# The odd layer of a two-layer encoder: normalisation moved behind the input projection, and the scan's input map put ahead of the output projection

**Trace summary.** One profiled execution on the slowest core, in us unless ns is written; L12 is line 12 of the kernel. 1 busy time (PEld: TensorE's weight loads), 2 busy tenths in 40 slices (PEclk: granted clock), 3 DMA queues, 4 the chain that ended last, 5 costly groups with the idle time before them and its releaser, 6 DMA issues.

```text
span 3570.9 us, 49478 instructions; the slowest of 8 cores (3527.4 to 3570.9 us)
## 1 busy us (share of the span) xinstructions
PE 3228.9 (90%) x17255; PEld 1595.6 (45%) x17255; DVE 1397.5 (39%) x2358; ACT 1161.1 (33%) x2281; POOL 441.6 (12%) x355
## 2 busy tenths in 40 slices
PE   2427999979999999999999889899999999999998
PEld 2213555544444444444444546554444444444443
DVE  2604454545642122221222667766632322223222
ACT  1234565545531211122112234365522232223221
POOL 2013011110000000000001123230001111101100
PEclk9758999989999999999999889899999999999999
DMA  7781333247753111011112545558570111011100
GB/s 143 147 215 33 93 87 101 81 124 180 193 138 81 36 48 48 18 36 42 48 48 87 153 127 166 183 175 215 154 183 1 48 48 48 1 48 48 48 10 39
DMA packets 149136, 331.94 MB, mean 93 GB/s; under 512 B 82464, under 2 KB 82720, under 8 KB 141600
## 3 DMA queue, kind: packets, MB, share of 16 engines
q1 hardware_dynamic: 141120, 252.72, 22.1%
q0 software_dynamic: 7776, 76.06, 11.4%
HBM read 256.91 MB, written 115.87 MB: 104 GB/s over the span
## 4 chain that ended last, share of the span: by engine, by line
PE 75%; DMA 9%; ACT 5%; SPq 3%; issue 3%; DVE 3%; POOL 1%; ACTq 0%; DVEq 0%; POOLq 0%
PE ps L588 68%; DMA scr_m<-stg 2%; PE ps L729 2%; ACT sq L964 1%; SPq L273 1%; POOL xC L511 1%; DMA mask<-c_mask 1%; ACT bsh L1105 1%; DMA xA<-scr_res 1%; SPq L267 1%; PE ps L561 1%; PE ps L912 1%; DMA scr_vw<-stg 1%; DVE xn L1275 1%; PE ps L783 1%
## 5 line engine op out<-in xcount | busy, mean ns | idle before, releaser
L588 PE MATMUL ps<-xn,wgu 128*128 128x512 bf16 x5632 | 1227.7, 380 | 10.4 <-ACT scr L1195 7.0
L588 PEld LDWEIGHTS ps<-xn,wgu 128*128 128x128 bf16 x5632 | 551.7, 98 | 680.1 <-issue 18.8
L1195 ACT ACTIVATE scr<-ps 128x512 f32<-128x512 f32 x352 | 210.0, 597 | 1339.7 <-PE ps L588 1339.0
L1583 DVE TENSOR_TENSOR hid<-scr,ps 128x512 bf16<-128x512 f32 x352 | 242.0, 688 | 954.5 <-PE ps L588 655.3
L588 PE MATMUL ps<-hid,wdn 128*128 128x512 bf16 x2816 | 612.5, 380 | 0.0
L588 PEld LDWEIGHTS ps<-hid,wdn 128*128 128x128 bf16 x2816 | 276.0, 98 | 332.5 <-issue 1.6
L588 PE MATMUL ps<-xn,l_wi 128*128 128x512 bf16 x1024 | 245.5, 397 | 21.3 <-DVE xn L1275 13.5
L588 PE MATMUL ps<-cpt,cvw 128*128 128x512 bf16 x1024 | 230.5, 385 | 5.7 <-ACT cpt L1169 5.7
L588 PE MATMUL ps<-cm,xn 128*128 128x512 bf16 x1024 | 223.9, 379 | 0.0
L1282 DVE TENSOR_TENSOR xA<-xA,ps 128x512 f32<-128x512 f32 x136 | 92.3, 686 | 322.1 <-PE ps L588 321.7
L580 POOL TENSOR_TENSOR rstd<-sq 128x512 f32<-128x512 bf16 x23 | 26.5, 1154 | 1466.6 <-ACT sq L964 1466.6
(11 more groups left out here) (264 smaller groups left out, 2995.9 us busy)
## 6 DMA issues: line engine op xcount, KB each, us to landing
xA<-scr_res SPq DMA_DIRECT2D x68, 512.0 KB, 6.4
xB<-scr_res SPq DMA_DIRECT2D x68, 512.0 KB, 6.6
scr_res<-xA SPq DMA_DIRECT2D x52, 512.0 KB, 4.3
scr_res<-xC SPq DMA_DIRECT2D x52, 512.0 KB, 4.9
scr_res<-xB SPq DMA_DIRECT2D x48, 512.0 KB, 3.3
xC<-scr_res SPq DMA_DIRECT2D x48, 512.0 KB, 6.9
wgu<-ffn_gu POOLq DMA_DIRECT2D x22, 1024.0 KB, 12.0
wdn<-ffn_dn POOLq DMA_DIRECT2D x8, 1408.0 KB, 29.5
```

Of the source, the lines that this page charges most:

```text
L588: i = pe.matmul(pb, lhs(k), rhs(k), start=k == 0, stop=k == n - 1)
L1195: a.activation(self.scr[:, hc % 2, :], self.bank_of(("ga", li, u, hc)), AF.Silu).then_inc(A.up(("ev", "ga", li, u, hc)))
L1583: v.tensor_tensor(self.hid[:, hc, :], self.scr[:, hc % 2, :], self.bank_of(("up", li, u, hc)), ALU.mult).then_inc(V.up(("hid", li, u, hc)))
```

**Starting point.**

| what | value |
|---|---|
| time, median of 3 runs (lowest, highest) | 3681.94 us (3569.88, 3725.1) |
| span of the profiled execution, slowest core | 3570.9 us (cores 3527.4 to 3570.9) |
| busy on that core: PE, DVE, ACT, POOL | 3228.9, 1397.5, 1161.1, 441.6 us |
| chain that ended last, share of PE | 75% |
| landing of a DMA scr_res<-xC, xC<-scr_res (median) | 4.9 us, 6.9 us |
| PE busy in 1950 to 2400 us, in nine stretches of 50 us | 45.4, 38.8, 38.0, 45.8, 47.2, 47.2, 46.5, 38.0, 48.8 us |
| granted clock in the same stretches | 0.86, 0.86, 0.76, 0.86, 0.90, 0.90, 0.85, 0.84, 1.00 |
| one pass over a 128x512 f32 tile: ACT L964, DVE L1644, POOL L511 | 0.62, 0.69, 1.64 us |

**Task.**

```python
def s5_layer(u, ...):                      # u: (batch, seq, 512), 32 groups of 16 channels, 64 complex states each
    bu = einsum(u_group, B_bar)            # complex input map
    x = associative_scan(x_t = a * x_{t-1} + bu_t)
    return real(einsum(x, C)) + d_skip * u

hn = rmsnorm(x, o_norm)
u = hn @ o_w_in                            # 1024 -> 512
y = s5_layer(u, ...)
o = gelu(y) @ o_w_out                      # 512 -> 2048
x = x + o[..., :1024] * sigmoid(o[..., 1024:])
```

**Patch.** The gain is applied to x on ScalarE (`act_scaled`), TensorE projects that without waiting for the norm, and VectorE multiplies by `rstd` when it moves `u` out of PSUM (`dve_u`), which also puts `u` in an order in which the two halves of a chunk are contiguous; GELU puts the order back. The squares of the tiles are added up on GpSimd (`pool_presum`), with one matmul instead of eight. The carry of the scan lies in a 65th column of each of 16 rows, and so in the scan itself, instead of small operations on `s5v`. TensorE's order becomes y(i), bu(i+2), out(i-1), u(i+3), with out(i-1) in banks 0 to 3 while tiles follow; SyncE's becomes unshuffle(i), store of the residual i-1, load of the residual i, send_u(i+3), load of x. The tables are made one column longer in the setup (not shown); in `act_rstd` the wait for the normalisation of the tile before becomes one for its `dve_u`.

```diff
-PRE = [(ps, i) for ps in ("F0", "F1") for i in range(1, NT)] + [("L1", 0)] + [("FN", i) for i in range(NT)]
+PRE = [(ps, i) for ps in ("F0", "F1") for i in range(1, NT)] + [("L1", i) for i in range(NT)] + [("FN", i) for i in range(NT)]
...
             self.unshuffle(sp, self.gy, self.gys, self.gy_in, i)
-            if 0 < i and i + 3 < NT:
+            if i > 0:
+                self.store_r(sp, i - 1)
+                self.load_r(sp, i)
+            if i + 3 < NT:
                 self.send_u(sp, i + 3)
-            if i + 3 < NT:
                 nxt = ("L1", i + 5) if i + 5 < NT else ("C1", i + 5 - NT)
                 self.load_x(sp, nxt[0], nxt[1], ("L1", i + 3))
             if i + 1 == NT:
                 self.load_x(sp, "C1", 2, None)
-            for c in range(4):
...
+        self.store_r(sp, NT - 1)
+
+    def store_r(self, sp, i):
+        G = self.G
+        for c in range(4):
+            sp.wait_ge(G.s, G["x", i, 2 * c + 1])
+            sp.dma_start(out=self.res_d[i][:, 2 * c:2 * c + 2, :], in_=self.xC[:, 2 * c:2 * c + 2, :]).then_inc(self.rst[c].up(("L1", i), 16), 16)
     def send_u(self, sp, i):
-        P, A = self.P, self.A
-        sp.wait_ge(A.s, A["ev", "u", i, 3])
+        P, V = self.P, self.V
+        sp.wait_ge(V.s, V["ev", "u", i, 3])
         if i >= 3:
             sp.wait_ge(P.s, P["y", i - 3, 3])
         self.shuffle(sp, self.ush[i % 3], self.u16, self.ush_in[i % 3], i)
...
+        self.pool_presum(g, ("L1", 3))
         for i in range(NT):
+            if i > 0:
+                self.pool_resid(g, i - 1)
+            if i + 4 < NT:
+                self.pool_presum(g, ("L1", i + 4))
             if i == NT - 3:
                 g.wait_ge(P.s, P["bu", NT - 1])
                 g.dma_start(out=self.ca[1][0][:], in_=self.m_d[1]).then_inc(self.cm_in.up(1, 16), 16)
             if i == NT - 2:
                 g.wait_ge(V.s, V["xs", NT - 1])
                 g.dma_start(out=self.ca[1][1][:], in_=self.vw_d[1]).then_inc(self.cvw_in.up(1, 16), 16)
-            for dc in range(8):
...
+        self.pool_resid(g, NT - 1)
...
+    def pool_resid(self, g, i):
+        V, G = self.V, self.G
+        for dc in range(8):
+            c = dc // 2
+            xr = self.xC[:, dc, :]
+            if dc % 2 == 0:
+                g.wait_ge(self.rin[c].s, self.rin[c]["L1", i])
+            g.wait_ge(V.s, V["glu", i, dc])
+            g.tensor_tensor(xr, xr, self.gate[(8 * i + dc) % 3], ALU.add).then_inc(G.up(("x", i, dc)))
...
             self.pe_down(pe, 0, last, dc, LOW)
-            if dc == 1:
+            if dc == 2:
                 self.pe_u(pe, 0)
-            if dc == 2:
-                self.pe_sums(pe, ("L1", 1), range(8), LOW)
             if dc == 3:
+                self.pe_presum(pe, ("L1", 1), LOW)
                 self.pe_u(pe, 1)
             if dc == 4:
                 self.pe_bu(pe, 0)
             if dc == 5:
-                self.pe_sums(pe, ("L1", 2), range(8), LOW)
-        self.pe_u(pe, 2)
+                self.pe_presum(pe, ("L1", 2), LOW)
+                self.pe_u(pe, 2)
         self.pe_bu(pe, 1)
         for i in range(NT):
             self.pe_y(pe, i)
+            if i + 3 < NT:
+                self.pe_presum(pe, ("L1", i + 3), LOW)
             if i + 2 < NT:
                 self.pe_bu(pe, i + 2)
-            if i == 0:
-                self.pe_sums(pe, ("L1", 3), range(8), LOW)
-            elif i + 3 < NT:
-                self.pe_u(pe, i + 3)
+            if i > 0:
+                self.pe_odd_out(pe, i - 1)
             if i == NT - 2:
                 for b in range(4):
                     self.pe_scores(pe, 1, 0, b)
-            if i == NT - 1:
...
+            if i + 3 < NT:
+                self.pe_u(pe, i + 3)
+            if self.odd_next(i) is not None:
+                self.pe_sums(pe, self.odd_next(i), range(8), LOW)
+        self.pe_ahead(pe, 1, 0)
+        self.pe_odd_out(pe, NT - 1)
+        self.pe_sums(pe, ("C1", 2), range(8))
     def odd_next(self, i):
-        if i + 4 < NT:
-            return ("L1", i + 4)
-        return ("C1", (0, 1, None, 2)[i + 4 - NT]) if i != NT - 2 else None
+        return ("C1", i - 4) if i in (4, 5) else None
     def pe_u(self, pe, i):
-        wi = self.l1_wi
+        P, A, wi = self.P, self.A, self.l1_wi
         if i == 0:
             pe.wait_ge(self.l1_in["wi"].s, self.l1_in["wi"]["all"])
         for cc in range(4):
-            first = self.xn_ready(pe, ("L1", i)) if cc == 0 else None
...
+            first = (lambda dc: pe.wait_ge(A.s, A["xg", i, dc])) if cc == 0 else None
+            self.group(pe, ("u", i, cc), "v", lambda dc: wi[:, dc, cc * 128:(cc + 1) * 128], lambda dc: self.xn[:, dc, :], 8, LOW, first=first)
     def pe_bu(self, pe, i):
@@ -909,8 +918,9 @@
             o = self.psum[:, 4 + 2 * part:6 + 2 * part, :].rearrange("p a b -> p (a b)")
             for q in range(16):
                 for half in range(2):
-                    n = pe.matmul(o[:, q * 64:(q + 1) * 64], self.w1[:, (q * 2 + part) * 2 + half, :], self.chunks(us[:, q, :], half), start=half == 0, stop=half == 1)
-        n.then_inc(P.up(("bu", i)))
+                    n = pe.matmul(o[:, q * 64:(q + 1) * 64], self.w1[:, (q * 2 + part) * 2 + half, :], us[:, q, 64 * half:64 * half + 64], start=half == 0, stop=half == 1)
...
-                pe.matmul(self.chunks(o, 1), m(self.kab[:, 1, q]), self.chunks(us[:, q, :], 0), start=False, stop=False)
+                pe.matmul(o[:, 64:128], m(self.kab[:, 1, q]), us[:, q, 0:64], start=False, stop=False)
...
-                self.group(pe, (nm, i, dc), rd, lambda kc: self.l1_wo[:, kc, o + dc * 128:o + (dc + 1) * 128], lambda kc: self.gy[:, kc, :], 4)
+                self.group(pe, (nm, i, dc), rd, lambda kc: self.l1_wo[:, kc, o + dc * 128:o + (dc + 1) * 128], lambda kc: self.gy[:, kc, :], 4,
+                           LOW if i + 3 < NT else ALL)
...
-    def act_u(self, a, i):
+    def act_scaled(self, a, i, dc):
+
         P, A = self.P, self.A
-        if i > 0:
...
+        s = slot("L1", i)
+        if dc == 0:
+            a.wait_ge(P.s, P["u", i - 1, 3] if i > 0 else P["up", 0, NT - 1, HC - 1])
+        a.activation(self.xn[:, dc, :], self.x[s][:, dc, :], AF.Copy, scale=self.gv[:, G_O + dc:G_O + dc + 1]).then_inc(A.up(("xg", i, dc)))
     def act_odd(self, a):
         P, V, A, G = self.P, self.V, self.A, self.G
-        self.act_u(a, 0)
+        for dc in range(8):
+            self.act_scaled(a, 0, dc)
         for i in (1, 2):
             self.act_squares(a, ("L1", i), range(8))
+            for dc in range(8):
+                self.act_scaled(a, i, dc)
             self.act_rstd(a, ("L1", i))
-            self.act_u(a, i)
+        self.act_squares(a, ("L1", 3), range(8))
         for i in range(NT):
             if i > 0:
                 a.wait_ge(self.gy_in.s, self.gy_in[i - 1])
             for k in range(4):
                 a.wait_ge(P.s, P["y", i, k])
-                a.activation(self.gys[:, 4 * k:4 * k + 4, :], self.bank_of(("y", i, k)).rearrange("p (j n) -> p j n", j=4), AF.Gelu).then_inc(A.up(("ev", "y", i, k)))
...
+                src = self.bank_of(("y", i, k)).rearrange("p (j h t n) -> p j h t n", h=2, t=4, n=16)
+                dst = self.gys[:, 4 * k:4 * k + 4, :].rearrange("p j (n h t) -> p j h t n", h=2, t=4)
+                for half in range(2):
+                    a.activation(dst[:, :, half], src[:, :, half], AF.Gelu).then_inc(A.up(("ev", "y", i, k)))
+            if i + 3 < NT:
+                self.act_rstd(a, ("L1", i + 3))
+            for dc in range(8):
+                if i > 0:
+                    self.act_sigmoid(a, i - 1, dc)
+                if i + 3 < NT:
+                    self.act_scaled(a, i + 3, dc)
             if i == NT - 2:
                 for b in range(4):
                     self.act_exp(a, 1, 0, b)
-            if i == NT - 1:
...
+            if i + 4 < NT:
+                self.act_squares(a, ("L1", i + 4), range(8))
+            if self.odd_next(i) is not None:
+                self.act_squares(a, self.odd_next(i), range(8))
+                self.act_rstd(a, self.odd_next(i))
+        for b in range(4):
+            self.act_turn(a, 1, 0, b)
+        for b in range(4):
+            self.act_exp(a, 1, 1, b)
+        for dc in range(8):
+            self.act_sigmoid(a, NT - 1, dc)
+        self.act_squares(a, ("C1", 2), range(8))
+        self.act_rstd(a, ("C1", 2))
+
+    def act_sigmoid(self, a, i, dc):
+        P, A, G = self.P, self.A, self.G
+        n = 8 * i + dc
+        a.wait_ge(P.s, P["gg", i, dc])
+        if n >= 3:
+            a.wait_ge(G.s, G["x", (n - 3) // 8, (n - 3) % 8])
+        a.activation(self.gate[n % 3], self.bank_of(("gg", i, dc)), AF.Sigmoid).then_inc(A.up(("ev", "gg", i, dc)))
...
+        self.dve_u(v, 0, range(4))
         resid(3)
+        self.dve_u(v, 1, range(4))
         resid(4)
-        self.dve_rotate(v, 0)
+        self.dve_rotate(v, 0, 0)
+        self.dve_rotate(v, 0, 1)
         resid(5)
```

(193 more changed lines are left out.)

80 lines of the change are left out of this document (7 added, 73 removed).

**After the run.** Slower: a run takes 2.0% more time than it did.

| | before | after |
|---|---|---|
| time, median of 5 runs each | 3580.39 us | 3677.68 us |
| ratio to before, 95% interval | | 1.0205 (1.0133 to 1.0278) |
| span of the profiled execution | 3570.9 us | 3665.6 us |
| mean span of its eight cores | 3549.3 us | 3620.2 us |
| first to last unshuffle (gy<-gys), mean of eight cores | 324.8 us | 370.9 us |

The kernel became about 2% slower, where a time within 0.3% of the one before (3585 us) had been forecast as the likeliest. The interval leaves out 1, so the slowdown is clear of the noise, but it spans 2%: whether it is over or under that stays open. The ratio leaves disturbed executions out, the medians do not: three of the five after were disturbed, so the ratio rests there on 3631.4 and 3667.2 us.

The account below looks back on a forecast made before the run. TensorE's program order was taken to set the odd layer's pace; savings of 49 us, a 46 us shuffle stall and about 8 us for banks gave about plus 5 on 3571. Forecast 3585 us, range 3525 to 3700.

Parts of the forecast that it names:

- The shuffle wait: Odd layer, ahead of bu(i+3): TensorE waits for the shuffled u, 9 to 14 us in each of four tiles, 46 us in all.
- the sum: Whole kernel: minus 49, plus 46, plus about 8, so about plus 5 us on a span of 3571.
- SyncE's queue: SyncE in the odd layer: send_u(i+3) stands behind unshuffle, residual store and reload, some 31 us until u is there.
- the term for the four banks: Output projection: 1 to 2 us more a tile where rotating back falls between products, about 8 us in the sum.
- The savings in a steady tile: Odd layer: sum matmuls save about 1.5 us a tile at full clock, bu's strided operand an estimated 3 us.
- the terms for bu and the sums: Odd layer: removing bu's strided operand saves 24 us in all, dropping seven of eight sum matmuls 10 us over seven tiles.
- The clock was a rival: Projections behind the stall: if it drops their clock, the kernel ends near 3650 us; no separate chance given.
- The 17.5 us for gy: TensorE in the odd layer before: listed among its largest single waits, at 17.5 us.
- The wait for xn: TensorE in the odd layer before: a 6.5 us wait for the normalised xn, which the change removes.
- the 15 us of the prediction: Prologue of the odd layer, with idle stretches for norms and sums: should give 15 us more saving.
- minus 49: Odd layer: the savings in the sum, from sum matmuls 10 us, bu's operand 24 us and the prologue 15 us.

**Why the prediction was wrong.**

The prediction put the time at 3585 us, as good as unchanged; the kernel became about 2% slower. The main cause of the slowdown is two waits of TensorE that follow each other in every steady tile of the odd layer. One is for the shuffle of u ahead of bu: 63.0 us in five waits, 11.3 to 14.9 us in each of four steady tiles. The other is for VectorE's products in the output projection: 44.9 us in 15 waits, 9.1 to 9.6 us a tile. The tile went from 44.8 to 57.6 us (mean of eight cores), although TensorE's busy time in it fell from some 41 to 33.6 us. Moving the input map of the scan (bu) behind the output projection, and nothing else, removes the first wait and gives a ratio of 1.0009 to the kernel before; moving the rotation back ahead of the products, and nothing else, removes most of the second and gives 1.0014. The changed kernel itself is at 1.0205. Either move alone undoes the slowdown, so neither wait alone is the cause: the savings pay for one of them, not for both.

Point by point:

- **The shuffle wait was foreseen.** The prediction added up unshuffle, store, reload and shuffle behind the end of the output projection, 31 us until u is there, and expected 9 to 14 us of stall in each of four tiles. Measured: 14.0, 14.9, 11.3 and 11.7 us, in all 52 us against the 46 of the sum, and 11.1 us in a fifth tile that it did not count. Its reason was half right. It named SyncE's queue; with the shuffle issued ahead of the store and the reload the tile gained only 2.5 us (57.6 to 55.1), since u itself leaves PSUM 16.8 us after the projection's end. TensorE's order exposes the wait: only u and y lie between one projection and the bu that needs that u.
- **The step that failed is the term for the four banks.** The prediction put "another 1 to 2 us a tile" on the rotation back among the products, about 8 us in all. It measured 9.1 to 9.6 us a tile and 44.9 us over the stage. The rotation's length was known (8.5 us of VectorE were expected, 10.1 passed), but the 1 to 2 us were given without a working, beside a VectorE load of 31 us a tile that looks harmless. What counts is the gap between two products: 5.9 us with part of the rotation in between, while four banks hold only two pairs of outputs. With the rotation moved ahead, and still four banks, the waits fell to 6.3 us.
- **More banks were the smaller lever.** With bu behind the projection, going from four to eight banks moved 18.7 us of the wait from the projection to bu, and the tile from 47.6 to 45.5 us only; from the first to the last unshuffle it gave 13.6 us. In the changed kernel's own order eight banks were not tried.
- **The savings in a steady tile were put too low, and one cost was left out.** TensorE's busy time fell by 7.7 us a tile (41.3 to 33.6), where the terms for bu and the sums make 4.5. bu takes 2.03 us at a granted clock of 1.00 and 3.57 us at 0.50, as in the steady tile, from 7.58 us: 4 us saved where 3 was the estimate. The output map y, for which the prediction had no term, went from 9.3 us at a granted clock of 0.82 to 5.4 us at 1.00, with the same number of matmuls. How much of that is the contiguous order and how much the clock, no run separates. But the new order of u has GELU write with a step, and GELU went from 0.60 us for 512 columns to 1.17 us for 256 (37.3 us for 32), from 2.4 to 9.3 us a tile. In the steady tiles of the changed kernel no wait for GELU stands, as the shuffle wait hides it; with bu behind the projection such waits appear, 1.3 to 4.3 us a tile. How much of them a GELU without the step would save, no run shows.
- **The clock was a rival, and is not the cause.** The prediction held it possible that the stall drops the clock for the projections behind it, and that the time ends near 3650 us. The number came close, but by luck. The clock did fall: it was 0.50 in bu behind the wait of 14.9 us, and 0.50 and 0.51 in the first microseconds behind the waits of 4.05 and 4.31 us. The output projection took 16.3 us at that, where 13.98 us at 1.00 was the time before, and u 9.8 us instead of 9.3. These 2.8 us are already in the 33.6 us of busy time. With the rotation ahead of the products the granted clock of two steady tiles is 0.80 as well, and that kernel is back at the time of before.
- **Two readings of the kernel before were off.** The 17.5 us for gy are three waits, the longest of 11.5 us, and not a single one; and the waits for xn, 6.5 us, come behind those for the squares, 6.7 us. The wait for xn was named as removed, but the sum has no term for it, nor for gy. The sum gives 3576 us; the step from there to 3585 has no term either.
- **The prologue gave less than the 15 us of the prediction.** Between the first two unshuffles 5.6 us were won (62.5 to 56.9), and the first came no earlier (2029 us before, 2039 us after, on the mean of eight cores): two waits of 19.1 and 14.6 us stand ahead of it, where the longest before was 6.8 us. That start varies: it was 2015 to 2028 us in the four experiments, whose order up to there is that of the changed kernel.
- **The book-keeping.** The mean span of the eight cores rose by 70.9 us. 46.1 us lie between the first and the last unshuffle, 1.3% of the span. 9.8 us lie ahead of the first, and 15.0 us behind the last. Those 15 us come from cores 4 and 5, which ran at a granted clock of 0.92 from 3000 us on, against 0.99 before and on the six other cores: they took 1246 and 1238 us behind the last unshuffle, the others 1198 to 1203. The four kernels of the experiments took 3.7 to 4.6 us more there than the kernel before. So neither of these two parts is put down to the change; what the profiles put down to it is the 1.3%. Within the stage the prediction's sum, minus 49, plus 46, plus 8, compares with an estimate of minus 62, plus 63, plus 45, where the minus 62 is what is left of the 46.1 us. The errors in the savings and in the shuffle wait nearly cancel, which is luck; the bank term alone, 37 us too low, is nearly the whole of the miss.

The page "Perfetto Trace Analysis" of the Trainium skill advises in "Matmul Optimizations" to leverage all eight PSUM banks. This case agrees in direction (ratio 0.9957 with eight banks, 1.0009 with four, both with bu behind the projection, and 13.6 us from the first to the last unshuffle), but the larger lever was what the reader of the banks does between two reads: moving the rotation ahead of the products gave 40.2 us over the same stretch, from the changed kernel.

**What to carry to other kernels.**

When a step is moved ahead of another on the busiest engine, write down the round trip of its input from the moment it can first start, and ask what work still stands between; here 31 to 33 us had 18 to 21 us of work to hide in. When a group of outputs is held to few banks, compare the longest gap between two reads of their reader, not its load per tile, with the time that the banks cover. Two such waits on one chain add up: try removing each alone before judging the rest of a rework.

**What the hardware showed.**

- 64 matmuls of bu with 64 columns took 7.58 us with an operand read at a step of 8 bf16 elements (16 bytes), at mean granted clocks of 0.73 and 0.61 alike. With a contiguous one they took 2.03 us at 1.00 and 3.57 us at 0.50. Timeline of PE after, the prologue:

```profile
1975.80 2.03 PE L921 MATMUL ps<-ush,w 128*128 128x64 bf16 x64
1977.88 4.70 PE L605 MATMUL ps<-hid,wdn 128*128 128x512 bf16 x21
```

- In the kernel before, the granted clock fell from 1.00 to 0.50, the level of 1.2 GHz, in the midst of this strided bu, with TensorE busy without a gap before it and in it. The projection behind it began at the low level. Table by windows of the kernel before (window, its length, busy time of PE, PEld, DVE, ACT, POOL, then the clock, DMA share, GB/s):

```profile
1980.00:1988.40 8.40, 8.40 (x41) 3.82 (x39) 0.00 (x0) 3.86 (x7) 0.00 (x0) 1.00 0.08 16
1988.40:1992.00 3.60, 3.60 (x33) 3.50 (x31) 0.69 (x1) 0.00 (x0) 0.00 (x0) 0.96 0.24 50
1992.00:1996.00 4.00, 4.00 (x37) 4.00 (x35) 0.00 (x0) 0.00 (x0) 0.00 (x0) 0.50 0.24 49
1996.00:2000.00 4.00, 4.00 (x14) 1.53 (x13) 3.64 (x4) 0.00 (x0) 0.00 (x0) 0.68 0.70 270
```

  33 matmuls in 3.6 us at 0.96 and 37 in 4.0 us at 0.50 are the same pace: here the clock did not set the speed of the strided form. The contiguous bu of the prologue after ran at 1.00 throughout. A busy TensorE is therefore, in these rows, no sign that the clock holds.

- ScalarE writing bf16 at a step of 16 bytes takes about twice as long for half the columns (groups by form, after): 1.17 us of busy time each for 256 columns, where 512 contiguous ones took 0.60 us. The mean of one, 1.61 us, is longer, as neighbours overlap.

```profile
L1245 ACT ACTIVATE gys<-ps 128x256 bf16<-128x256 f32 x32 | 37.3, 1613 | 0.0
```

- VectorE moves u out of PSUM by reading at a step of 8 f32 elements and writing contiguous runs of 16 bf16. It took 0.61 us for 256 columns, where a product of 512 contiguous f32 columns (L1700) took 0.69 us:

```profile
L1692 DVE TENSOR_TENSOR u<-ps,rstd 128x256 bf16<-128x256 f32 x32 | 17.6, 605 | 1.2 <-PE ps L605 1.2
```

The page "SBUF — State Buffer" of the Trainium skill, in "Door 1: The DMA port swizzle", says that SBUF has 16-byte lines and that each access which crosses to a new line pays. The points on TensorE's operand and on ScalarE's writes agree with that, at a step of exactly 16 bytes: 7.58 against 2.03 us, and 1.17 us for 256 columns against 0.60 us for 512. What a smaller step would cost, no run here shows.
